# Order of low-part and high-part products, of column blocks and of down products in a SwiGLU loop on TensorE

## The chip, the cores and the metric

The kernel runs on one core of one Trainium2 chip. The metric is the device time of one execution in microseconds (us), of which three runs were taken. Each run's trace also gives a span, from the first to the last instruction of the program.

## What is computed

Two decoder layers over 256 positions of width 1024, all in float32. Each layer is a half-step SwiGLU feed-forward, a mixer of two attention groups, and a second half-step SwiGLU. The change touches only the feed-forwards, of which there are four (two in each of two layers):

```python
def swiglu(t, w_gate, w_up, w_down):
    return (jax.nn.silu(t @ w_gate) * (t @ w_up)) @ w_down
...
    for l in range(DEPTH):
        x = x + 0.5 * swiglu(rmsnorm(x, ffn1_norm[l]), ffn1_w_gate[l], ffn1_w_up[l], ffn1_w_down[l])
...
        x = x + 0.5 * swiglu(rmsnorm(x, ffn2_norm[l]), ffn2_w_gate[l], ffn2_w_up[l], ffn2_w_down[l])
```

The gate and up matrices are 1024 x 2816, the down matrix 2816 x 1024.

## The kernel before

**Split products.** Every float32 number is kept as a high part and a low part, both in a rounded format that TensorE multiplies in one pass. A product is the sum of three: high by high, high by low, low by high. Weights arrive by DMA in halves of 512 KB into a ring of four buffers (`raw`). For each half ScalarE (ACT) writes the high part (`whi`, L555) and VectorE (DVE) the low part (`wlo`, L905). When the low part is done, `split_done` lets SyncE load the next half, and lets TensorE (PE) use this one.

**Units and their slots.** Two halves make a unit. `whi` and `wlo` hold six units, and a unit may be overwritten when TensorE has counted `unit_freed` far enough. The count of each unit comes from the list that `units_in_freed_order` writes out, which repeats by hand the order in which TensorE's code frees them.

**Groups.** A feed-forward runs over 11 groups of 256 inner columns (`NG`), and a group has three units: two of gate and up columns, one of down rows. Group 0 has a form of its own (`up_rows`, one half of the positions after the other, then `transpose_h`). From group 1 on, a unit of columns `c` (0 or 1) is two blocks, `columns(g, c, 0)` for the gate and `columns(g, c, 1)` for up. In a block the weights are the stationary operand. Eight matmuls take `whi` against high and low activations of all 256 positions side by side (512 columns, L1379), and eight take `wlo` against the high activations alone (256 columns, L1386). Both add into one PSUM bank, `UV[c][:, j, :]`. The two sums of a bank are joined on the way to `h`: `gate_copy` (L618) and `gate_sum` (L987), `silu_wide` (L622), `up_copy` (L626) and `up_sum` (L991), `wide_product` (L996). Then `h` is split in two: `h_high` (L630) and `h_low` (L1001), which write buffers of `ht_hi` and `ht_lo` that `wide_h` picks. `h_low` counts `h_w_split`. `down(g, c, t)` then multiplies half `c` of the group's `h` for positions `t` into the accumulators `A[t]`: six matmuls of 512 columns (L1316, L1319, L1320).

**Order.** Nothing is scheduled by a planner: each engine runs its own code in the order written. Groups 2 to 9 run in a loop of two groups (`ffn_step` on TensorE, `ffn_group` on ScalarE and VectorE). Group 1 and group 10 (`last_group`) are written out, and group 10 already has the order of blocks that the change gives to the loop.

**The entry of a feed-forward.** The first block of group 1, `columns(l, f, 1, 0, 0, amid=...)`, has two transposes of `h` (L1371) between its first eight and its second eight matmuls. They wait for `gate_times_up` (L977 on VectorE), which waits for `silu_block` (L610), which waits for the products just ahead of the block.

Of the kernel before, what the change touches and what calls it, by code (L numbers as in the profile page):

```python
# [24 lines left out]
P = 128  # L25
D = 1024
SEQ = 256
# [6 lines left out]
NG = FF // GC  # L34
# [54 lines left out]
def units_in_freed_order():  # L89

    order = []
    for l in range(DEPTH):
        for f in range(2):
            at = l * LU + FFN_AT[f]
            order += [at, at + 1]
            for g in range(1, NG - 1):
                order += [at + 3 * g, at + 3 * g - 1, at + 3 * g + 1]
            order += [at + FFN_UNITS - 3, at + FFN_UNITS - 2, at + FFN_UNITS - 4, at + FFN_UNITS - 1]
            if f == 0:
                order += range(at + FFN_UNITS, at + FFN_UNITS + MIX_UNITS)  # L100
    return order
# [12 lines left out]
def hybrid_trunk(nc, x_in, stream, norm_gains, norm_cols, small_gains, col_gains, rope, out):  # L114
    with ExitStack() as ctx:
        def sb(name, shape, dt=F32):
            return ctx.enter_context(nc.sbuf_tensor(name, shape, dt))

        def pb(name, shape):
            return ctx.enter_context(nc.psum_tensor(name, shape, F32))  # L120
# [12 lines left out]
        acts = sb("acts", [P, 2 * TB, KD, P], F32R)  # L133
        act_hi, act_lo = acts[:, 0:TB], acts[:, TB:2 * TB]
# [51 lines left out]
        UV = [pb(f"UV{t}", [P, 2, 512]) for t in range(TB)]  # L186
# [6 lines left out]
        unit_freed = sem("unit_freed")  # L193
# [31 lines left out]
        h_w_split = sem("h_w_split")  # L225
# [101 lines left out]
        def sub_no(l, f, g, c, i=0):  # L327

            return i * 2 + ((l * 2 + f) * SUBS + (g - 1) * 2 + c + 1)

        def wide_h(g, c):

            at = 2 if g == NG - 1 and c == 1 else c
            return ht_hi[:, at, :, :], ht_lo[:, at, :, :]

        def whi_half(unit, half):
            return whi[:, SLOT[unit], half * HC:(half + 1) * HC]

        def wlo_half(unit, half):
            return wlo[:, SLOT[unit], half * HC:(half + 1) * HC]  # L340
# [207 lines left out]
        def _(act):  # L548
            def split(unit, half, i=0):

                n, freed = half_no(unit, half), freed_before(unit)
                act.wait_ge(raw_landed[n % RAW], i * (16 * 6 // RAW) + 16 * (n // RAW + 1))
                if half == 0 and freed:
                    act.wait_ge(unit_freed, i * 3 + freed)
                act.activation(whi_half(unit, half), raw[:, n % RAW, :], ACT.Copy).then_inc(hi_done, 1)  # L555
# [60 lines left out]
            def gate_copy(l, f, g, c, i=0):  # L616
                act.wait_ge(block_done, 2 * sub_no(l, f, g, c, i) - 1)
                act.activation(gate_b, UV[c][:, 0, SEQ:512], ACT.Copy).then_inc(gate_copied, 1)  # L618
# [5 lines left out]
            def up_copy(l, f, g, c, i=0):  # L624
                act.wait_ge(block_done, 2 * sub_no(l, f, g, c, i))
                act.activation(up_b, UV[c][:, 1, SEQ:512], ACT.Copy).then_inc(up_copied, 1)  # L626

            def h_high(l, f, g, c, i=0):
                act.wait_ge(h_w_ready, sub_no(l, f, g, c, i))
                act.activation(wide_h(g, c)[0], heads(h_w, TB), ACT.Copy).then_inc(h_w_hi_done, 1)  # L630

            def ffn_group(l, f, g, i=0):

                at = l * LU + FFN_AT[f] + 3 * g
                gate_copy(l, f, g, 0, i)
                split(at + 3, 0, i)
                silu_wide(l, f, g, 0, i)
                up_copy(l, f, g, 0, i)
                split(at + 3, 1, i)
                h_high(l, f, g, 0, i)  # L640
                split(at + 4, 0, i)
                gate_copy(l, f, g, 1, i)
                split(at + 4, 1, i)
                silu_wide(l, f, g, 1, i)
                up_copy(l, f, g, 1, i)
                split(at + 5, 0, i)
                h_high(l, f, g, 1, i)
                split(at + 5, 1, i)

            def last_group(l, f):  # L650
# [249 lines left out]
        def _(dve):  # L900
            def split(unit, half, i=0):

                n = half_no(unit, half)
                dve.wait_ge(hi_done, i * 6 + (n + 1))
                dve.tensor_tensor(wlo_half(unit, half), raw[:, n % RAW, :],  # L905
                                  whi_half(unit, half).bitcast(F32), ALU.subtract).then_inc(split_done, 1)
# [78 lines left out]
            def gate_sum(l, f, g, c, i=0):  # L985
                dve.wait_ge(gate_copied, sub_no(l, f, g, c, i))
                dve.tensor_tensor(gate_s, UV[c][:, 0, 0:SEQ], gate_b, ALU.add).then_inc(gate_summed, 1)  # L987

            def up_sum(l, f, g, c, i=0):
                dve.wait_ge(up_copied, sub_no(l, f, g, c, i))  # L990
                dve.tensor_tensor(up_s, UV[c][:, 1, 0:SEQ], up_b, ALU.add).then_inc(up_summed, 1)  # L991

            def wide_product(l, f, g, c, i=0):
                dve.wait_ge(up_summed, sub_no(l, f, g, c, i))
                dve.wait_ge(silu_w_done, sub_no(l, f, g, c, i))
                dve.tensor_tensor(h_w, silu_w, up_s, ALU.mult).then_inc(h_w_ready, 1)  # L996

            def h_low(l, f, g, c, i=0):
                dve.wait_ge(h_w_hi_done, sub_no(l, f, g, c, i))
                hi, lo = wide_h(g, c)  # L1000
                dve.tensor_tensor(lo, heads(h_w, TB), hi.bitcast(F32), ALU.subtract).then_inc(h_w_split, 1)  # L1001

            def ffn_group(l, f, g, i=0):

                at = l * LU + FFN_AT[f] + 3 * g
                gate_sum(l, f, g, 0, i)
                split(at + 3, 0, i)
                up_sum(l, f, g, 0, i)
                split(at + 3, 1, i)
                wide_product(l, f, g, 0, i)  # L1010
                h_low(l, f, g, 0, i)
                split(at + 4, 0, i)
                gate_sum(l, f, g, 1, i)
                split(at + 4, 1, i)
                up_sum(l, f, g, 1, i)
                split(at + 5, 0, i)
                wide_product(l, f, g, 1, i)
                h_low(l, f, g, 1, i)
                split(at + 5, 1, i)

            def last_group(l, f):
# [287 lines left out]
        def _(pe):  # L1309
# [64 lines left out]
            def columns(l, f, g, c, j, i=0, freed=0, amid=None):  # L1374

                unit = l * LU + FFN_AT[f] + 3 * g + c
                half_split(unit, j, i)
                for k in range(KD):
                    last = pe.matmul(UV[c][:, j, :], whi_half(unit, j)[:, k * P:(k + 1) * P], acts[:, :, k, :],  # L1379
                                     start=k == 0, stop=False, skip_group_check=True)  # L1380
                    if k == 0 and freed:
                        last.then_inc(unit_freed, freed)
                if amid:
                    amid()
                for k in range(KD):
                    last = pe.matmul(UV[c][:, j, 0:SEQ], wlo_half(unit, j)[:, k * P:(k + 1) * P], act_hi[:, :, k, :],  # L1386
                                     start=False, stop=k == KD - 1, skip_group_check=True)
                last.then_inc(block_done, 1)

            def down(l, f, g, c, t, i=0, freed=0):  # L1390

                unit = l * LU + FFN_AT[f] + 3 * g + 2
                if g == 0:
                    pe.wait_ge(ht_ready, ffn_no(l, f, t))
                else:
                    pe.wait_ge(h_w_split, sub_no(l, f, g, c, i))
                if t == 0:
                    half_split(unit, c, i)
                hi, lo = wide_h(g, c)
                for n in range(2):  # L1400
                    w = slice(n * 512, (n + 1) * 512)
                    last = product(A[t][:, n, :], hi[:, t, :], lo[:, t, :],
                                   whi_half(unit, c)[:, w], wlo_half(unit, c)[:, w],
                                   g == 0 and c == 0, g == NG - 1 and c == 1, freed if n == 0 else 0)
                    if g == NG - 1 and c == 1:
                        last.then_inc(sum_ready, 1)

            def ffn_step(l, f, g, i=0):

                columns(l, f, g, 0, 0, i)  # L1410
                columns(l, f, g, 0, 1, i)
                down(l, f, g - 1, 1, 0, i, freed=1)
                down(l, f, g - 1, 1, 1, i)
                columns(l, f, g, 1, 0, i, freed=1)
                columns(l, f, g, 1, 1, i)
                down(l, f, g, 0, 0, i, freed=1)
                down(l, f, g, 0, 1, i)

# [394 lines left out]
```

## Time and profile before

| what | value |
|---|---|
| median of three runs | 937.29 us (937.19 to 937.37) |
| span of the profiled execution | 935.2 us |
| median less span | 2.1 us |
| TensorE busy | 922.3 us, 99% of the span |
| TensorE weight loads | 784.0 us, 84% |
| VectorE / ScalarE busy | 624.9 us, 67% / 533.6 us, 57% |
| granted TensorE clock | 9 of 10 or more in all 40 slices of the span |

The profile page gives no time of the profiled execution other than its span, so sums are made on the span, and the 2.1 us around it are taken as they are. Matmuls overlap: a record shows 0.39 us for one of 512 columns, while the next starts 0.23 us later. What a run of them takes is therefore read from start to start.

### The profile page before, as it was taken

The numbers are of one execution on the slowest core, as the hardware profiler recorded it, in microseconds if no ns is written. First come the engines' busy times: TensorE is split into PE (matmuls) and PEld (weight loads), VectorE is DVE, ScalarE is ACT, GpSimd is POOL, SyncE is SP. The second block draws the span as 40 slices with busy tenths as digits, with TensorE's granted clock in tenths as the row PEclk, the third lists the DMA queues.
The fourth block names the chain that finished last, engine by engine and source line by source line (L and its number), as shares of the span: only waits on it lengthen the run. The fifth ranks groups of instructions, "written<-read, shape, count | busy, mean of one in ns | idle before, by whom it ended". The sixth has DMA issues, their size and how long they took to land.

```text
span 935.2 us, 14752 instructions
## 1 busy us (share of the span) xinstructions
PE 922.3 (99%) x4970; PEld 784.0 (84%) x4970; DVE 624.9 (67%) x937; ACT 533.6 (57%) x1034; POOL 74.6 (8%) x159
## 2 busy tenths in 40 slices
PE   7999999999999999999999999999999999999998
PEld 5888888888788888888888888888887888888887
DVE  5766666685887666666676666666858776666663
ACT  7655554566875555554555555555669565555551
POOL 3000000023320000000020000000342100000000
PEclk9999999999999999999999999999999999999999
DMA  7855555551064755555556555555501566555541
GB/s 290 267 184 191 191 185 196 179 184 65 23 223 156 250 183 190 192 189 193 180 160 239 197 183 189 193 189 175 199 1 65 199 207 207 194 185 193 188 157 46
DMA packets 45814, 165.43 MB, mean 177 GB/s; under 512 B 5296, under 2 KB 5296, under 8 KB 45776
## 3 DMA queue, kind: packets, MB, share of 16 engines
q1 hardware_dynamic: 44496, 160.98, 50.2%
q0 software_dynamic: 992, 3.42, 1.2%
q8 instruction: 23, 0.38, 0.2%
q10 hardware_dynamic: 288, 0.54, 0.1%
q14 instruction: 15, 0.12, 0.0%
HBM read 163.86 MB, written 1.05 MB: 176 GB/s over the span
## 4 chain that ended last, share of the span: by engine, by line
PE 92%; DVE 3%; ACT 2%; issue 1%; DMA 1%; DVEq 1%; POOL 0%; SPq 0%; POOLq 0%
PE UV L1379 31%; PE UV L1386 16%; PE A L1316 12%; PE A L1319 11%; PE A L1320 11%; PE UV L1316 2%; PE UV L1320 2%; PE UV L1319 2%; PE UV L1641 1%; PE UV L1331 1%; ACT work L791 1%; DMA raw<-stream 1%; DVE wlo L905 1%; PE UV L1622 1%; PE A L1608 0%
## 5 line engine op out<-in xcount | busy, mean ns | idle before, releaser
L905 DVE TENSOR_TENSOR wlo<-raw,whi 128x1024 fp32r<-128x1024 f32 x304 | 370.5, 1224 | 127.8 <-ACT whi L555 127.3
L555 ACT ACTIVATE whi<-raw 128x1024 fp32r<-128x1024 f32 x304 | 317.0, 1051 | 11.2 <-DMA raw<-stream 11.0
L1379 PE MATMUL UV<-acts,whi 128*128 128x512 f32 x1280 | 318.8, 391 | 0.0
L1379 PEld LDWEIGHTS UV<-acts,whi 128*128 128x128 f32 x1280 | 234.9, 188 | 46.8 <-DVE wlo L905 1.5
L1386 PEld LDWEIGHTS UV<-acts,wlo 128*128 128x128 f32 x1280 | 174.3, 190 | 12.1
L1386 PE MATMUL UV<-acts,wlo 128*128 128x256 f32 x1280 | 178.8, 283 | 0.0
L1316 PE MATMUL A<-whi,ht_hi 128*128 128x512 f32 x352 | 138.2, 392 | 0.0
L1319 PE MATMUL A<-wlo,ht_hi 128*128 128x512 f32 x352 | 137.9, 392 | 0.0
L1320 PE MATMUL A<-whi,ht_lo 128*128 128x512 f32 x352 | 137.0, 389 | 0.0
L630 ACT ACTIVATE ht_hi<-work 128x256 fp32r<-128x256 f32 x80 | 33.4, 418 | 121.9 <-DVE work L996 121.9
L626 ACT ACTIVATE work<-UV 128x256 f32<-128x256 f32 x80 | 30.7, 384 | 88.8 <-PE UV L1386 88.6
L618 ACT ACTIVATE work<-UV 128x256 f32<-128x256 f32 x80 | 30.7, 383 | 87.4 <-PE UV L1386 87.4
L1320 PEld LDWEIGHTS A<-whi,ht_lo 128*128 128x128 f32 x352 | 66.1, 188 | 14.4
L1316 PEld LDWEIGHTS A<-whi,ht_hi 128*128 128x128 f32 x352 | 66.4, 189 | 11.6
L1319 PEld LDWEIGHTS A<-wlo,ht_hi 128*128 128x128 f32 x352 | 66.4, 189 | 10.7
L991 DVE TENSOR_TENSOR work<-UV,work 128x256 f32<-128x256 f32 x80 | 34.0, 425 | 50.5 <-ACT work L626 50.5
L1001 DVE TENSOR_TENSOR ht_lo<-work,ht_hi 128x256 fp32r<-128x256 f32 x80 | 34.0, 425 | 38.7 <-ACT ht_hi L630 38.7
L1316 PE MATMUL A<-whi,acts 128*128 128x512 f32 x136 | 55.2, 406 | 0.0
L459 POOL TENSOR_TENSOR sums<-sums,consts 128x1 f32<-128x1 f32 x12 | 8.7, 722 | 579.5 <-ACT qkn L577 390.6
L1320 PE MATMUL A<-whi,acts 128*128 128x512 f32 x136 | 53.2, 392 | 0.0
L1319 PE MATMUL A<-wlo,acts 128*128 128x512 f32 x136 | 53.1, 390 | 0.0
L987 DVE TENSOR_TENSOR work<-UV,work 128x256 f32<-128x256 f32 x80 | 33.9, 424 | 24.3 <-ACT work L618 24.3
(217 smaller groups left out, 849.6 us busy)
## 6 DMA issues: line engine op xcount, KB each, us to landing
raw<-stream SPq DMA_DIRECT2D x304, 512.0 KB, 3.3
gain<-norm_gains POOLq DMA_DIRECT2D x5, 512.0 KB, 5.7
out<-x SPq DMA_DIRECT2D x4, 256.0 KB, 2.1
sgain<-small_gains POOLq DMA_DIRECT2D x2, 324.0 KB, 4.1
x<-x_in SPq DMA_DIRECT2D x1, 512.0 KB, 3.6
x<-x_in ACTq DMA_DIRECT2D x1, 512.0 KB, 7.5
cs<-rope POOLq DMA_DIRECT2D x1, 128.0 KB, 5.4
cgain<-col_gains POOLq DMA_DIRECT2D x2, 1.0 KB, 4.2
```

Source lines behind the costliest of these rows:

```text
L555: act.activation(whi_half(unit, half), raw[:, n % RAW, :], ACT.Copy).then_inc(hi_done, 1)
L618: act.activation(gate_b, UV[c][:, 0, SEQ:512], ACT.Copy).then_inc(gate_copied, 1)
L630: act.activation(wide_h(g, c)[0], heads(h_w, TB), ACT.Copy).then_inc(h_w_hi_done, 1)
L905: dve.tensor_tensor(wlo_half(unit, half), raw[:, n % RAW, :], whi_half(unit, half).bitcast(F32), ALU.subtract).then_inc(split_done, 1)
L987: dve.tensor_tensor(gate_s, UV[c][:, 0, 0:SEQ], gate_b, ALU.add).then_inc(gate_summed, 1)
L991: dve.tensor_tensor(up_s, UV[c][:, 1, 0:SEQ], up_b, ALU.add).then_inc(up_summed, 1)
L1001: dve.tensor_tensor(lo, heads(h_w, TB), hi.bitcast(F32), ALU.subtract).then_inc(h_w_split, 1)
L1316: first = pe.matmul(dst, hi, w_hi, start=start, stop=False, skip_group_check=True)
L1319: pe.matmul(dst, hi, w_lo, start=False, stop=False, skip_group_check=True)
L1320: return pe.matmul(dst, lo, w_hi, start=False, stop=stop, skip_group_check=True)
L1379: last = pe.matmul(UV[c][:, j, :], whi_half(unit, j)[:, k * P:(k + 1) * P], acts[:, :, k, :], start=k == 0, stop=False, skip_group_check=True)
L1386: last = pe.matmul(UV[c][:, j, 0:SEQ], wlo_half(unit, j)[:, k * P:(k + 1) * P], act_hi[:, :, k, :], start=False, stop=k == KD - 1, skip_gr ...
```

## The change

Three edits go together. In a column block the eight matmuls of 256 columns (`wlo`) now come first and open the accumulation, and the eight of 512 columns (`whi`) follow. In a group of the loop the four column blocks now come one after another, and both down products behind them (the second half of the group before, then the first half of this group); before, one of them stood in the middle. So the second half of `h` lives longer, and it alternates between two buffers by the parity of the group. ScalarE's and VectorE's lists and the order of freed units follow.

```diff
             for g in range(1, NG - 1):
-                order += [at + 3 * g, at + 3 * g - 1, at + 3 * g + 1]
+                order += [at + 3 * g] + ([at + 2, at + 4] if g == 1 else [at + 3 * g + 1, at + 3 * g - 1])
...
-            at = 2 if g == NG - 1 and c == 1 else c
+            at = c * (1 + g % 2)
...
                 h_high(l, f, g, 0, i)
+                gate_copy(l, f, g, 1, i)
                 split(at + 4, 0, i)
-                gate_copy(l, f, g, 1, i)
-                split(at + 4, 1, i)
                 silu_wide(l, f, g, 1, i)
                 up_copy(l, f, g, 1, i)
+                split(at + 4, 1, i)
+                h_high(l, f, g, 1, i)
                 split(at + 5, 0, i)
-                h_high(l, f, g, 1, i)
                 split(at + 5, 1, i)
...
                 for k in range(KD):
-                    last = pe.matmul(UV[c][:, j, :], whi_half(unit, j)[:, k * P:(k + 1) * P], acts[:, :, k, :],
-                                     start=k == 0, stop=False, skip_group_check=True)
+                    low = pe.matmul(UV[c][:, j, 0:SEQ], wlo_half(unit, j)[:, k * P:(k + 1) * P], act_hi[:, :, k, :],
+                                    start=k == 0, stop=False, skip_group_check=True)
                     if k == 0 and freed:
-                        last.then_inc(unit_freed, freed)
+                        low.then_inc(unit_freed, freed)
                 if amid:
                     amid()
                 for k in range(KD):
-                    last = pe.matmul(UV[c][:, j, 0:SEQ], wlo_half(unit, j)[:, k * P:(k + 1) * P], act_hi[:, :, k, :],
+                    last = pe.matmul(UV[c][:, j, :], whi_half(unit, j)[:, k * P:(k + 1) * P], acts[:, :, k, :],
                                      start=False, stop=k == KD - 1, skip_group_check=True)
                 last.then_inc(block_done, 1)
...
                 columns(l, f, g, 0, 0, i)
                 columns(l, f, g, 0, 1, i)
+                pe.wait_ge(h_w_split, sub_no(l, f, g - 1, 1, i))
+                columns(l, f, g, 1, 0, i, freed=1)
+                columns(l, f, g, 1, 1, i)
                 down(l, f, g - 1, 1, 0, i, freed=1)
                 down(l, f, g - 1, 1, 1, i)
-                columns(l, f, g, 1, 0, i, freed=1)
-                columns(l, f, g, 1, 1, i)
                 down(l, f, g, 0, 0, i, freed=1)
                 down(l, f, g, 0, 1, i)
```

**TensorE at the entry of a feed-forward, before.** The rows begin with the last product of group 0; `UV0` and `UV1` are the PSUM banks of the two column units, the row with `ident` is the pair of transposes, the last row opens the first down product.

```order
L1320 MATMUL UV1<-whi,acts 128x512
L1379 MATMUL UV0<-acts,whi 128x512 x8
L1371 MATMUL UV1<-ident,work 128x128 x2
L1386 MATMUL UV0<-acts,wlo 128x256 x8
L1316 MATMUL A0<-whi,ht_hi 128x512
```

The same place after the change (in the changed file L1379 is the `wlo` matmul and L1386 the `whi` one):

```order
L1320 MATMUL UV1<-whi,acts 128x512
L1379 MATMUL UV0<-acts,wlo 128x256 x8
L1371 MATMUL UV1<-ident,work 128x128 x2
L1386 MATMUL UV0<-acts,whi 128x512 x8
L1316 MATMUL A0<-whi,ht_hi 128x512
```

What stands between the last product of group 0 and the transposes changes from eight matmuls of 512 columns to eight of 256.

**TensorE in the first group of the loop, before.** A down product is shown by its first row alone; L1396 is the register work for its wait on `h_w_split`.

```order
L1379 MATMUL UV0<-acts,whi 128x512 x8
L1386 MATMUL UV0<-acts,wlo 128x256 x8
L1396 ISA
L1312 REGISTER_ALU
L1316 MATMUL A0<-whi,ht_hi 128x512
...
L1379 MATMUL UV1<-acts,whi 128x512 x8
L1386 MATMUL UV1<-acts,wlo 128x256 x8
L1396 REGISTER_ALU
L1312 REGISTER_ALU
L1316 MATMUL A0<-whi,ht_hi 128x512
```

The same group after; the row of L1412 belongs to the wait that now stands between the two column units.

```order
L1379 MATMUL UV0<-acts,wlo 128x256 x8
L1386 MATMUL UV0<-acts,whi 128x512 x8
L1412 ISA
L1312 REGISTER_ALU
L1379 MATMUL UV1<-acts,wlo 128x256 x8
L1386 MATMUL UV1<-acts,whi 128x512 x8
L1312 REGISTER_ALU
L1316 MATMUL A0<-whi,ht_hi 128x512
...
L1396 REGISTER_ALU
L1312 REGISTER_ALU
L1316 MATMUL A0<-whi,ht_hi 128x512
```

The down product of the group before moved from between the column units to behind them. The number of matmuls of each kind is the same.

**ScalarE in the first group of the loop, before,** from the split that follows the first `h_high` on; L555 is a split, L618 and L626 are the copies out of `UV1`, L630 is the second `h_high`.

```order
L555 ACTIVATE whi<-raw 128x1024
L617 ISA
L618 ACTIVATE work<-UV1 128x256
L555 ACTIVATE whi<-raw 128x1024
L622 ACTIVATE work<-work 128x256
L626 ACTIVATE work<-UV1 128x256
L554 REGISTER_ALU
L555 ACTIVATE whi<-raw 128x1024
L630 ACTIVATE ht_hi<-work 128x256
L555 ACTIVATE whi<-raw 128x1024
```

The same stretch after:

```order
L617 ISA
L618 ACTIVATE work<-UV1 128x256
L552 REGISTER_ALU
L554 REGISTER_ALU
L555 ACTIVATE whi<-raw 128x1024
L622 ACTIVATE work<-work 128x256
L626 ACTIVATE work<-UV1 128x256
L555 ACTIVATE whi<-raw 128x1024
L630 ACTIVATE ht_hi<-work 128x256
L554 REGISTER_ALU
L555 ACTIVATE whi<-raw 128x1024 x2
```

Three of the four splits moved back behind steps of the second chain, and the last two (the group's down unit) now stand together behind the second `h_high`.

## Rows read from the trace of the kernel before

**Rows 1.** The page's head, TensorE's busy time and its granted clock by slices.

```profile
span 935.2 us, 14752 instructions
PE 922.3 (99%) x4970; PEld 784.0 (84%) x4970; DVE 624.9 (67%) x937; ACT 533.6 (57%) x1034; POOL 74.6 (8%) x159
...
PEclk9999999999999999999999999999999999999999
```

**Rows 2.** Waits of TensorE's weight loads: total us, times, longest.

```profile
PEld UV L1379 <- DVE wlo L905: 1.5, 4, 0.4
...
PEld UV L1371 <- DVE work L977: 0.2, 1, 0.2
```

**Rows 3.** Busy time by stretch: us, PE, PEld, DVE, ACT, POOL, PEclk, DMA share, GB/s.

```profile
330.00:460.00 130.00, 130.00 (x693) 112.26 (x692) 82.73 (x112) 68.45 (x111) 0.00 (x0) 1.00 0.55 190
```

**Rows 4.** Timeline, TensorE in the loop: start us, us, engine, line, operation, tiles, shape, count.

```profile
60.98 1.98 PE L1379 MATMUL UV<-acts,whi 128*128 128x512 f32 x8
62.79 1.12 PE L1386 MATMUL UV<-acts,wlo 128*128 128x256 f32 x8
63.74 2.00 PE L1379 MATMUL UV<-acts,whi 128*128 128x512 f32 x8
65.58 1.11 PE L1386 MATMUL UV<-acts,wlo 128*128 128x256 f32 x8
66.54 0.40 PE L1316 MATMUL A<-whi,ht_hi 128*128 128x512 f32 x1
...
69.28 0.39 PE L1379 MATMUL UV<-acts,whi 128*128 128x512 f32 x1
```

**Rows 5.** Timeline, entry of the first feed-forward, TensorE and VectorE.

```profile
24.67 1.69 PEld L1379 LDWEIGHTS UV<-acts,whi 128*128 128x128 f32 x8 [0.45 <-DVE wlo L905]
24.67 2.11 PE L1379 MATMUL UV<-acts,whi 128*128 128x512 f32 x8
...
25.67 0.41 DVE L977 TENSOR_TENSOR work<-work,UV 128x256 f32<-128x256 f32 x1
...
26.62 0.38 PE L1371 MATMUL UV<-ident,work 128*128 128x128 f32 x2
...
26.76 1.20 PE L1386 MATMUL UV<-acts,wlo 128*128 128x256 f32 x8
...
27.80 0.40 PE L1316 MATMUL A<-whi,ht_hi 128*128 128x512 f32 x1
```

**Rows 6.** The same, entry of the fourth feed-forward.

```profile
760.92 0.41 DVE L977 TENSOR_TENSOR work<-work,UV 128x256 f32<-128x256 f32 x1
...
763.04 0.40 PE L1316 MATMUL A<-whi,ht_hi 128*128 128x512 f32 x1
```

**Rows 7.** Timeline, the first pair of transposes of the first feed-forward.

```profile
20.97 0.42 DVE L977 TENSOR_TENSOR work<-work,UV 128x256 f32<-128x256 f32 x1 [0.90 <-ACT work L610]
...
21.45 0.20 PEld L1371 LDWEIGHTS UV<-ident,work 128*128 128x128 f32 x2 [0.24 <-DVE work L977]
...
21.64 0.48 PE L1316 MATMUL UV<-whi,acts 128*128 128x512 f32 x1
...
21.96 0.39 PE L1319 MATMUL UV<-wlo,acts 128*128 128x512 f32 x1
```

**Rows 8.** Timeline, end of the last feed-forward: the chain of the last half of h.

```profile
923.66 0.40 PE L1316 MATMUL A<-whi,ht_hi 128*128 128x512 f32 x1
923.86 0.38 ACT L626 ACTIVATE work<-UV 128x256 f32<-128x256 f32 x1 [1.50 <-PE UV L1386]
...
925.64 0.42 DVE L1001 TENSOR_TENSOR ht_lo<-work,ht_hi 128x256 fp32r<-128x256 f32 x1 [0.48 <-ACT ht_hi L630]
...
926.19 0.19 PEld L1316 LDWEIGHTS A<-whi,ht_hi 128*128 128x128 f32 x1
```

**Rows 9.** The page's groups of the two splits, and its row of weight loads.

```profile
L905 DVE TENSOR_TENSOR wlo<-raw,whi 128x1024 fp32r<-128x1024 f32 x304 | 370.5, 1224 | 127.8 <-ACT whi L555 127.3
L555 ACT ACTIVATE whi<-raw 128x1024 fp32r<-128x1024 f32 x304 | 317.0, 1051 | 11.2 <-DMA raw<-stream 11.0
...
raw<-stream SPq DMA_DIRECT2D x304, 512.0 KB, 3.3
```

More of the change, by code:

```diff
@@ L1008, in ffn_group @@
                 up_sum(l, f, g, 0, i)
+                wide_product(l, f, g, 0, i)
                 split(at + 3, 1, i)
-                wide_product(l, f, g, 0, i)
                 h_low(l, f, g, 0, i)
+                gate_sum(l, f, g, 1, i)
                 split(at + 4, 0, i)
-                gate_sum(l, f, g, 1, i)
+                up_sum(l, f, g, 1, i)
+                wide_product(l, f, g, 1, i)
                 split(at + 4, 1, i)
-                up_sum(l, f, g, 1, i)
+                h_low(l, f, g, 1, i)
                 split(at + 5, 0, i)
-                wide_product(l, f, g, 1, i)
-                h_low(l, f, g, 1, i)
                 split(at + 5, 1, i)
```

## The prediction

> **What bounds the kernel now.** I read the page first: TensorE is busy 99% of the span, at the full granted clock in every slice, and its weight loads 84% [rows 1]. "Busy" could hide gaps, so the second view is the waits of TensorE and its weight loads. Of all lines that the change touches only two appear there: the block at a feed-forward's entry waited four times for its weights' low part, 1.5 us in all, and the transposes of `h` waited once, 0.2 us [rows 2]. No column block or down product of the loop appears. The third view is a stretch inside a loop: in 130 us TensorE is busy 130 us, while VectorE has 82.7 and ScalarE 68.5 [rows 3]. Fourth, the timeline of one column unit and one down product, from start to start: eight high matmuls take 1.81 us after a down product (60.98 to 62.79) and 1.84 after a run of low ones (63.74 to 65.58), eight low ones 0.95, two blocks 5.56, and the down product 2.74 (66.54 to 69.28) [rows 4]. Nothing stands between them. So the loop is a closed string of matmuls at the full clock, and an order alone can gain there only what changes from one run of matmuls to the next.
>
> **The loop: two orders, one length.** The change keeps each count: per group four runs of high, four of low matmuls and two down products. What it could alter is the seams. One is visible: a run of 512-column matmuls behind a run of low ones takes about 0.03 us more (1.84 against 1.81; the down product 2.74 against 12 x 0.227 = 2.72), and the first low matmul gives 0.01 back [rows 4]. Before, each of the 160 low runs is followed by such a run, of the next block or of a down product. After, each is followed by its own block's high run. Same number of seams, so I put zero. No row shows the seam inside one bank, so its bounds are: it vanishes, -160 x 0.02 = -3.2 us, or it doubles, +3.2. I take zero because the extra 0.03 follows alike whether the next run is high matmuls into a column bank or a down product into `A` [rows 4], so the target seems not to matter.
>
> The new wait on `h_w_split` between the column units asks for the same half of `h` at the same place where the down product asked for it before, so it is no new wait. Behind it, the second half's need moves away: before it had one down product and two blocks (2.74 + 5.5 = 8.3 us) from its block's end to its use, now 11.0. The first half keeps 8.3 us (two blocks and one down product, in the other order).
>
> The chain from a block's end to `h_low`'s end takes 926.06 - 923.66 = 2.4 us with no split in between [rows 8]. In the loop at most two splits on each engine can stand in it, 2 x 1.22 + 2 x 1.05 = 4.6 us if none overlap [rows 9], so 7.0 at worst against 8.3: no wait.
>
> **The weights.** The down unit's slot is now freed as third in the group instead of second, when the first half's down product starts, 13.8 us into a group of 16.6 (four blocks 11.1, one down product 2.7). ScalarE waits for it in front of the last two splits. Queued behind them is the next group's `gate_copy`, due at 16.6 + 2.8 = 19.4; the two splits take 2 x 1.05, so they end near 16.0 and VectorE's near 17.3 [rows 9]. What they made is used a whole group later. SyncE's queue refills a raw buffer when VectorE has split it; the buffers are needed again at the earliest some 6 us later and a load lands in 3.3 us [rows 9]. These are estimates from the rows' durations; I put zero for all of it, and if the 1.7 us of cover were missing in some groups, some tenths of a us.
>
> **The end of a feed-forward.** Group 10 keeps its order. Its last half of `h` is ready at 926.06 and the weight load that needs it starts at 926.19 [rows 8], so the margin is about 0.1 us. The seam moves out of the two down products that cover this chain, and the cover shrinks by 0.03. Still covered: zero; if not, at most 4 x 0.03 = 0.1 us.
>
> **The entry of a feed-forward: here it costs.** Four times, the pair of transposes stands in the middle of the first block. Before, the eight high matmuls ahead of it run from 24.67 to 26.62, and `gate_times_up` ends at 25.67 + 0.41 = 26.08, so the transposes' input is ready 0.5 us early [rows 5]. After, only eight low matmuls stand ahead. A low run that begins behind a hiccup needs about 1.04 us (26.76 to 27.80), so from 24.67, where the block still has to wait for the low weights [rows 2, 5], it ends at 25.71. TensorE then stands still until 26.08 plus the hand-over, 0.4 us, and the high matmuls, which were the cover, come behind.
>
> The price is worked out to the start of the first down product. The nearest row for transposes that wait is the first pair of the same feed-forward: `gate_times_up` ended at 21.39, the weight load followed at 21.45, the next 512-column matmul at 21.64 and the one after at 21.96 [rows 7]. So: 26.08 + 0.05 hand-over = 26.13; + 0.19 to the first high matmul = 26.32; + 1.95 for eight of them with a delayed first, as in 24.67 to 26.62 [rows 5] = 28.27, less 0.01 because this first one takes 0.32, not 0.33. The down product starts at 28.26 against 27.80: **0.46 us**. At the fourth feed-forward: 760.92 + 0.41 + 0.05 + 0.19 + 1.94 = 763.51 against 763.04, 0.47 [rows 6]. The other two repeat it. The down product that follows no longer comes behind a low run, so 0.03 comes back each time. 4 x (0.46 - 0.03) = **+1.7 us**. What follows is the closed string, so nothing absorbs it. Bounds: nothing, if the cover is found elsewhere, and 4 x (0.46 + 0.24), with the wait of rows 7 once more, = 2.8.
>
> Can the high matmuls overtake? In rows 7 the product behind the waiting transposes starts only after them, so no. The Trainium skill, in "TensorE: Matmul & The Clock Gate" (Part 3, "The mechanism"), says the same: matmuls start and end in program order. The same page's table also has a reorder window that pulls weight loads ahead of matmuls in flight; if that let the block fill the gap, the term would be nothing and the time 937.3, which is the third rival below.
>
> **Sum.** 935.2 + 1.7 = 936.9 us of span; with the 2.1 us around it 939.0. I take the profiled execution for a typical one (the three runs lie within 0.2 us), so the median goes from 937.29 to 939.0.
>
> **Rivals.**
> 1. *Slower by far: a low run at a block's head cannot hide its first weight load behind the block's wait.* Before, each block's wait is followed by long matmuls, now by short ones. Price from the stalled block's first step, 0.33 instead of 0.23 (24.67, the run of 1.95 against 1.81): 0.1 us x 160 = 16 us, 955 us; it decides from 0.02 us a block. Against it: the long matmul before the seam gives more cover than the low one did, and a first low matmul shows no delay behind high ones [rows 4].
> 2. *Faster: the seam behind a low run vanishes inside one bank.* -3.2 + 1.7 = -1.5, 935.8 us. For it only that no row shows the case; against it rows 4.
> 3. *The entry costs nothing*, since something fills the gap or `gate_times_up` comes sooner: 937.3 us. Against it: VectorE's list there is unchanged, and it has a split in front of it up to 25.7 [rows 5].
>
> The change also doesn't do what it might: the longer time for the second half of `h` removes no wait, since there was none.
>
> **How the numbers follow.** The forecast, 939.0 us, has 0.72; by itself it spans 938.5 to 939.6 (0.35 to 0.55 us an entry, and some tenths of the loop). Rival 3 has 0.09, rival 2 0.09, rival 1 in all sizes 0.10. The range takes in rivals 2 (most of it) and 3 and the smaller sizes of rival 1: 936.0 to 940.2. About 0.2%, 1.9 us, is what a measurement of this kernel tells from no change. The forecast lies just inside it, at +0.18%; of its 0.72 I give 0.50 to same and 0.22 to slower, since +1.9 us is well within its own span. With the rivals: slower 0.22 + 0.10 = 0.32; same 0.50 + 0.09 + 0.05 = 0.64; faster 0.04, from a seam that gives more than its bound.
>
> **What would show it.** Entry: in TensorE's waits the transposes of `h` (L1371) wait for L977 about 0.4 us at each of four entries, and the first down product starts 3.6 us after its block instead of 3.13. Loop: two column units and two down products still take 16.6 us a group, and no L1379, L1386 or down line joins the list of waits. Chain: the second `h_low` of a group ends some 7 us before its down product. Wrong would be: a group longer or shorter than 16.6 us by over 0.02, a wait for `unit_freed` that reaches TensorE, or transposes that don't wait.

## The result, and the profile after

The changed kernel takes 939.18 us (median of 14 runs, 938.63 to 940.43) against 937.37 us before (14 runs beside them). The ratio is 1.0019, 95% interval 1.0013 to 1.0026: slower by 1.8 us or 0.2%, small, but the interval leaves out 1. The forecast was 939.0.

The page of the changed kernel, its head, TensorE's busy time and its clock, to be set against [rows 1]:

```profile
span 936.9 us, 14752 instructions
PE 923.5 (99%) x4970; PEld 784.8 (84%) x4970; DVE 621.2 (66%) x937; ACT 537.0 (57%) x1034; POOL 74.5 (8%) x159
...
PEclk9999999999999999999999999999999999999999
```

The number of instructions and the clock are the same. The span is 1.7 us longer, but TensorE's busy time only 1.2: some of the loss is time in which TensorE stands, though a span also holds a start-up that varies (see "The span" below).

The waits of its weight loads after, against [rows 2]. In the changed file L1379 is the low (`wlo`) matmul and L1386 the high (`whi`) one:

```profile
PEld UV L1371 <- DVE work L977: 2.1, 5, 0.5
...
PEld UV L1379 <- DVE wlo L905: 1.5, 4, 0.4
```

The block's wait for its weights is the same 1.5 us. The transposes' wait grew from 0.2 us in one place to 2.1 in five. No other line that the change touches has joined the list.

The timeline of the first feed-forward's entry after, against [rows 5]; the last three rows are the fourth feed-forward's, against [rows 6]. The first row is the last product of group 0:

```profile
24.14 0.39 PE L1320 MATMUL UV<-whi,acts 128*128 128x512 f32 x1
...
24.54 1.22 PE L1379 MATMUL UV<-acts,wlo 128*128 128x256 f32 x8
25.54 0.41 DVE L977 TENSOR_TENSOR work<-work,UV 128x256 f32<-128x256 f32 x1
26.01 0.20 PEld L1371 LDWEIGHTS UV<-ident,work 128*128 128x128 f32 x2 [0.45 <-DVE work L977]
26.01 0.44 PE L1371 MATMUL UV<-ident,work 128*128 128x128 f32 x2 [0.25 <-DVE work L977]
...
26.18 1.69 PEld L1386 LDWEIGHTS UV<-acts,whi 128*128 128x128 f32 x8
26.20 2.09 PE L1386 MATMUL UV<-acts,whi 128*128 128x512 f32 x8
...
28.14 0.39 PE L1316 MATMUL A<-whi,ht_hi 128*128 128x512 f32 x1
...
761.13 1.21 PE L1379 MATMUL UV<-acts,wlo 128*128 128x256 f32 x8
762.13 0.41 DVE L977 TENSOR_TENSOR work<-work,UV 128x256 f32<-128x256 f32 x1
...
764.72 0.39 PE L1316 MATMUL A<-whi,ht_hi 128*128 128x512 f32 x1
```

From the block's start to the first down product it is 28.14 - 24.54 = 3.60 us, 3.13 before; at the fourth, 764.72 - 761.13 = 3.59. The low run is over, the product of L977 ends at 25.95, and 0.06 us later the weight load of the transposes starts. Nothing fills the gap: the high run's first weight load starts at 26.18, behind them. TensorE's weight loads wait 0.45 us here and its matmuls 0.25, since the record of the last low matmul reaches to 25.76.

The last product of group 0 in the trace of the kernel before:

```profile
24.26 0.39 PE L1320 MATMUL UV<-whi,acts 128*128 128x512 f32 x1
```

From there to the first down product it was 27.80 - 24.26 = 3.54 us; it is 28.14 - 24.14 = 4.00 now. This measure takes in the wait ahead of the block too, and experiments 4 and 8 need it.

TensorE in the loop after, against [rows 4]: one whole group, of each down product's matmuls only the first shown.

```profile
61.29 1.12 PE L1379 MATMUL UV<-acts,wlo 128*128 128x256 f32 x8
62.24 2.00 PE L1386 MATMUL UV<-acts,whi 128*128 128x512 f32 x8
64.08 1.11 PE L1379 MATMUL UV<-acts,wlo 128*128 128x256 f32 x8
65.03 2.00 PE L1386 MATMUL UV<-acts,whi 128*128 128x512 f32 x8
66.88 1.11 PE L1379 MATMUL UV<-acts,wlo 128*128 128x256 f32 x8
...
72.46 0.39 PE L1316 MATMUL A<-whi,ht_hi 128*128 128x512 f32 x1
...
77.90 1.11 PE L1379 MATMUL UV<-acts,wlo 128*128 128x256 f32 x8
```

In the trace of the kernel before, one whole group behind the row at 60.98 [rows 4] stands this row:

```profile
77.59 1.98 PE L1379 MATMUL UV<-acts,whi 128*128 128x512 f32 x8
```

A group takes 77.90 - 61.29 = 16.61 us, as before (77.59 - 60.98). Every high run now stands behind a low one and takes 1.84 or 1.85, and the two down products take 2.72 each (72.46 to 77.90 is 5.44), where they took 2.74: the seam has moved into the blocks, and the sum has stayed.

ScalarE and VectorE in that group of the changed kernel, its timeline from the second `h_high` on:

```profile
74.00 0.42 ACT L630 ACTIVATE ht_hi<-work 128x256 fp32r<-128x256 f32 x1
...
75.17 0.42 DVE L1001 TENSOR_TENSOR ht_lo<-work,ht_hi 128x256 fp32r<-128x256 f32 x1
75.61 2.01 ACT L555 ACTIVATE whi<-raw 128x1024 fp32r<-128x1024 f32 x2 [1.19 <-PE A L1316]
76.70 2.36 DVE L905 TENSOR_TENSOR wlo<-raw,whi 128x1024 fp32r<-128x1024 f32 x2 [1.11 <-ACT whi L555]
```

The new wait of ScalarE is there: 1.19 us for the freed slot of the down unit, in every group of the loop (32 times in the list of waits, 38.2 us). No delay of TensorE comes of it: the splits end at 77.62 and 79.06, 16.3 and 17.8 us into the group, what waits behind them is not due before 19.4, and the group is no longer than before.

### The profile page after: what moved, and what is told of

It reads as the page before. It is cut to its first block, busy times and chain, and to the rows that moved or that the text cites. A ratio compares the mean times of both kernels' runs of the same rounds, so it can differ in the third digit from the quotient of the medians.

```text
span 936.9 us, 14752 instructions
## 1 busy us (share of the span) xinstructions
PE 923.5 (99%) x4970; PEld 784.8 (84%) x4970; DVE 621.2 (66%) x937; ACT 537.0 (57%) x1034; POOL 74.5 (8%) x159
## 3 DMA queue, kind: packets, MB, share of 16 engines
q0 software_dynamic: 992, 3.42, 1.1%
## 4 chain that ended last, share of the span: by engine, by line
PE 90%; DVE 4%; ACT 3%; issue 1%; DMA 1%; DVEq 1%; POOL 0%; SPq 0%; ACTq 0%
PE UV L1386 31%; PE UV L1379 16%; PE A L1316 11%; PE A L1320 11%; PE A L1319 11%; DVE wlo L905 2%; PE UV L1316 1%; PE UV L1320 1%; PE UV L1319 1%; PE UV L1642 1%; PE UV L1331 1%; ACT work L791 1%; DMA raw<-stream 1%; ACT whi L555 1%; PE UV L1623 1%
## 5 line engine op out<-in xcount | busy, mean ns | idle before, releaser
L555 ACT ACTIVATE whi<-raw 128x1024 fp32r<-128x1024 f32 x304 | 314.6, 1053 | 50.6 <-PE A L1316 38.2
L1386 PE MATMUL UV<-acts,whi 128*128 128x512 f32 x1280 | 320.9, 392 | 0.0
L1386 PEld LDWEIGHTS UV<-acts,whi 128*128 128x128 f32 x1280 | 230.2, 189 | 41.2
L1379 PEld LDWEIGHTS UV<-acts,wlo 128*128 128x128 f32 x1280 | 174.3, 190 | 13.6 <-DVE wlo L905 1.5
L1379 PE MATMUL UV<-acts,wlo 128*128 128x256 f32 x1280 | 178.9, 283 | 0.0
L618 ACT ACTIVATE work<-UV 128x256 f32<-128x256 f32 x80 | 30.6, 383 | 163.4 <-PE UV L1386 163.4
L626 ACT ACTIVATE work<-UV 128x256 f32<-128x256 f32 x80 | 30.7, 384 | 89.7 <-PE UV L1386 89.7
L1316 PE MATMUL UV<-whi,acts 128*128 128x512 f32 (+2 forms) x112 | 41.0, 366 | 2.5 <-DVE acts L953 1.2
L1320 PE MATMUL UV<-whi,acts 128*128 128x512 f32 (+2 forms) x112 | 39.2, 350 | 0.0
```

What stands on the lines that cost most here:

```text
L1316: first = pe.matmul(dst, hi, w_hi, start=start, stop=False, skip_group_check=True)
L1320: return pe.matmul(dst, lo, w_hi, start=False, stop=stop, skip_group_check=True)
L1379: low = pe.matmul(UV[c][:, j, 0:SEQ], wlo_half(unit, j)[:, k * P:(k + 1) * P], act_hi[:, :, k, :], start=k == 0, stop=False, skip_group_ch ...
```

## The experiments

Two theories stood against each other. **Cover:** the loss is the cover that the transposes lost at four entries. **Loop:** the loss comes from the loop, its seams or the order of its groups. All ratios are to the kernel before, run on the same chip beside the experiments (median 937.34 us for the first four, 937.26 for the last four). The changed kernel was not run again beside them; its 939.18 us stands beside a median of 937.37 before, so a difference from it carries some 0.1 us more of doubt. "Seam" means a place where matmuls of 512 columns (wide ones) follow a run of low ones.

**1. The entry high first again.** The changed kernel; only the block with the transposes goes back (`low` and `high` are the two loops of eight matmuls, the argument opens the accumulation).

```diff
+                runs = (low, high) if amid is None else (high, low)
+                runs[0](True)
+                if amid:
+                    amid()
+                runs[1](False)
```

> The changed kernel with one thing undone: the first block of each feed-forward's group 1, the one with the transposes in its middle, runs its high matmuls first again; everything else, the loop included, stays changed. Cover theory (the loss is the lost cover of the transposes, 4 x 0.43 us): the time falls by 1.7 to 1.8 us to that of before, ratio to before 0.9995 to 1.0005, the transposes wait for nothing at three or four of the four entries, and the first down product starts 3.13 us after its block. Loop theory (the loss comes from 160 seams or from the order of the groups): it stays within 0.3 us of the changed kernel, ratio about 1.0019.

Measured: 937.4 us, ratio 1.0001 (0.9992 to 1.001). The transposes wait in one place only, 0.3 us, as before, and the first down product starts 3.12 us after its block (25.40 to 28.52). The whole loss is gone with four of the 160 blocks undone, and the low-first loop with its new order is still in.

**2. The entry low first alone.** The kernel before; only that block changes.

```diff
+                runs = (low, high) if amid is not None else (high, low)
```

> The kernel before with one thing changed: the first block of group 1 runs its low matmuls first; all other blocks and the order of the groups stay as before. Cover theory: all of the loss appears, +1.7 to +1.9 us, ratio 1.0018 to 1.0020, transposes waiting 0.4 to 0.5 us at each of four entries. Loop theory: ratio 1.000, within 0.3 us of before.

Measured: 939.11 us, ratio 1.002 (1.0011 to 1.0029). The transposes' wait is 2.1 us in five places, and the first down product starts 3.60 us after its block (24.50 to 28.10), both as in the changed kernel. The whole loss appears without anything of the loop.

**3. The product ahead of the split.** The changed kernel, with two of VectorE's steps exchanged, so that what the transposes wait for comes sooner.

```diff
                 split(at + 3, 0)
-                split(at + 3, 1)
                 gate_times_up(l, f, 1)
+                split(at + 3, 1)
```

> The changed kernel in which VectorE takes the product that the transposes wait for ahead of one split instead of behind it, so it is ready about 0.5 us sooner; TensorE's order is the changed one. Cover theory: the transposes' wait of about 0.45 us at each entry shrinks to below 0.1, and the time falls by 1.6 to 1.8 us, ratio 1.0000 to 1.0003. Loop theory: no change against the changed kernel, ratio 1.0019.

Measured: 937.04 us, ratio 0.9998 (0.9989 to 1.0008). Its timeline at the first entry:

```profile
24.45 1.22 PE L1379 MATMUL UV<-acts,wlo 128*128 128x256 f32 x8
24.88 0.42 DVE L977 TENSOR_TENSOR work<-work,UV 128x256 f32<-128x256 f32 x1 [0.48 <-ACT work L610]
...
25.51 0.38 PE L1371 MATMUL UV<-ident,work 128*128 128x128 f32 x2
...
27.58 0.39 PE L1316 MATMUL A<-whi,ht_hi 128*128 128x512 f32 x1
```

The product ends at 25.30 instead of 25.95, the transposes run straight behind the low run, and the down product starts 3.13 us after the block, as before the change. The transposes' wait is back to 0.3 us in one place. TensorE's order is the changed one, so the order alone does not make the loss; the late input does. The fall of 2.1 us is a little over the 1.6 to 1.8 expected, which the interval does not tell apart.

**4. No cover at all.** The changed kernel with the transposes ahead of the whole block.

```diff
-                columns(l, f, 1, 0, 0, freed=1, amid=lambda: transpose_h(l, f, 1))
+                transpose_h(l, f, 1)
+                columns(l, f, 1, 0, 0, freed=1)
```

> A dose: the changed kernel with the two transposes ahead of the whole first block, so not even the low matmuls stand ahead of them. Cover theory: the low run of about 1 us moves behind the wait as well, so the first down product starts about 0.95 us later at each entry, +3.8 us on the changed kernel, 943.0 us, ratio 1.0060. Loop theory: at most the wait itself, which is not on the path by this theory, ratio 1.0019 to 1.0025.

Measured: 943.19 us, ratio 1.0062 (1.0048 to 1.0076). The list of waits has 7.6 us for the transposes, up to 1.9 in one place:

```profile
24.22 0.39 PE L1320 MATMUL UV<-whi,acts 128*128 128x512 f32 x1
...
26.10 0.44 PE L1371 MATMUL UV<-ident,work 128*128 128x128 f32 x2 [1.49 <-DVE work L977]
26.29 1.19 PE L1379 MATMUL UV<-acts,wlo 128*128 128x256 f32 x8
27.32 2.00 PE L1386 MATMUL UV<-acts,whi 128*128 128x512 f32 x8
29.16 0.39 PE L1316 MATMUL A<-whi,ht_hi 128*128 128x512 f32 x1
```

The low run, 1.03 us, has moved behind the wait. The high run gives 0.10 of it back, since its first matmul no longer comes straight behind the wait (1.84 us against 1.94). From the last product of group 0 to the down product it is 29.16 - 24.22 = 4.94 us, 0.94 more than in the changed kernel, where 0.95 was expected. The medians differ by 4.0 us, 3.8 expected.

**5. The order of the groups alone.** The changed kernel with high matmuls first in every block, as before; the order of blocks and down products, the buffers and the other engines' lists stay changed. The diff is that of the block, taken back.

> The changed kernel with high matmuls first in every block, as before: what is left of the change is the order of the groups, the buffers and the lists of the other engines. If that part is worth nothing: ratio 0.9995 to 1.0005, 937.3 us. If it gained or lost and the low-first loop hid it by the opposite: ratio off by over 0.0008, some 0.7 us or more either way.

Measured: 937.4 us, ratio 0.9999 (0.999 to 1.0008). That part is worth nothing that the interval, 0.9 us either way, would show. The traces are finer: from the first block of group 1 to the end of the span it takes 935.1 - 24.50 = 910.6 us, 910.5 before, and a group of the loop 16.61 (60.81 to 77.42).

**6. Low runs paired.** This and the next ask what the seams are worth, the term that the prediction had put at zero because their number stays. Here it falls: the gate block runs high first, the up block low first.

```diff
+                runs = (low, high) if j == 1 else (high, low)
```

> The changed kernel, but the gate block runs high first and the up block low first, so two low runs meet and one run of sixteen takes the place of two of eight; the entry block is high first again. 76 of 160 seams from low to high runs disappear. Seam theory (each seam costs about 0.018 us net, 0.026 behind it less 0.008 at the head of the low run): 76 x 0.018 = -1.4 us against before, 935.9 us, ratio 0.9985. If a seam's extra time only makes up for the head of the low run, or grows with its length: ratio 0.9995 to 1.0005.

Measured: 935.79 us, ratio 0.9982 (0.9973 to 0.9991). The four blocks of a group in its timeline (L1389 high, L1381 low):

```profile
62.31 1.98 PE L1389 MATMUL UV<-acts,whi 128*128 128x512 f32 x8
64.13 2.08 PE L1381 MATMUL UV<-acts,wlo 128*128 128x256 f32 x16
66.04 3.82 PE L1389 MATMUL UV<-acts,whi 128*128 128x512 f32 x16
69.69 2.08 PE L1381 MATMUL UV<-acts,wlo 128*128 128x256 f32 x16
71.61 2.00 PE L1389 MATMUL UV<-acts,whi 128*128 128x512 f32 x8
...
78.89 1.98 PE L1389 MATMUL UV<-acts,whi 128*128 128x512 f32 x8
```

Sixteen high matmuls behind sixteen low ones take 3.65 us (66.04 to 69.69), 16 x 0.227 = 3.63 and 0.02 more. The extra time belongs to the seam and does not grow with the run. The group takes 16.58 us instead of 16.61, with two seams fewer.

**7. Seams doubled.** The changed kernel; outside the entries a block runs four low, four high, four low, four high (the argument is now the range of the matmuls).

```diff
+                    low(range(0, 4))
+                    high(range(0, 4))
+                    low(range(4, KD))
+                    high(range(4, KD))
```

> The changed kernel, but each block outside the entries runs four low, four high, four low, four high: twice the seams, with the same matmuls. Seam theory: 156 more at 0.013 to 0.018 us, +2.0 to +2.8 us on the changed kernel, 941.2 to 942.0 us, ratio 1.0041 to 1.0049. If a seam costs nothing net: ratio 1.0019 as the changed kernel.

Measured: 942.14 us, ratio 1.0047 (1.0034 to 1.0061), 3.0 us above the changed kernel for 156 more seams: 0.019 us each, a little over the range that was expected. One group of the loop begins and ends with

```profile
62.98 0.64 PE L1381 MATMUL UV<-acts,wlo 128*128 128x256 f32 x4
...
79.67 0.64 PE L1381 MATMUL UV<-acts,wlo 128*128 128x256 f32 x4
```

It takes 16.69 us, 0.08 more for four more seams, 0.02 each. Experiment 6 gives (937.26 - 935.79) / 76 = 0.019 by the medians, with an interval from 0.011 to 0.033, and 0.02 by its group.

**8. Paired, and the high part early.** Experiment 6, with the exchange of experiment 3, and with the first block's high matmuls waiting for the high part of their weights alone.

```diff
-                half_split(unit, j, i)
+                if amid:
+                    pe.wait_ge(hi_done, half_no(unit, j) + 1)
+                else:
+                    half_split(unit, j, i)
...
                 if amid:
                     amid()
+                    half_split(unit, j, i)
```

> The paired kernel with two more edits at the entry: the high matmuls of the first block wait only for the high part of the weights (the low part is waited for behind the transposes), and VectorE takes the transposes' product ahead of one split. The entry's wait for the low part, 1.5 us over four entries in the list of waits, of which 0.3 us lies under the matmul in flight at each, should go: about 0.2 us an entry. Both theories of the loss agree here, it is a try at a faster kernel: 0.8 us below the paired kernel, 935.1 us, ratio 0.9977; if the wait only moves behind the transposes, no change against the paired kernel.

Measured: 934.67 us, ratio 0.9972 (0.9961 to 0.9982), below both kernels: 2.6 us under the one before, 4.5 under the changed one. The wait for the low part has left the list of waits, and its first entry reads:

```profile
23.92 0.39 PE L1320 MATMUL UV<-whi,acts 128*128 128x512 f32 x1
...
24.15 1.98 PE L1392 MATMUL UV<-acts,whi 128*128 128x512 f32 x8
24.76 0.42 DVE L977 TENSOR_TENSOR work<-work,UV 128x256 f32<-128x256 f32 x1 [0.58 <-ACT work L610]
...
25.97 0.38 PE L1371 MATMUL UV<-ident,work 128*128 128x128 f32 x2
...
26.10 1.19 PE L1384 MATMUL UV<-acts,wlo 128*128 128x256 f32 x8
...
27.13 0.39 PE L1316 MATMUL A<-whi,ht_hi 128*128 128x512 f32 x1
```

From the last product of group 0 to the down product it is 27.13 - 23.92 = 3.21 us, 3.54 before. Of the 0.33, 0.18 lies ahead of the block, which no longer waits for the low part (0.23 against 0.41), and 0.13 in the high run, whose first matmul is no longer held up (1.82 against 1.95). At the other three entries it is 0.20 to 0.21 each (3.42 to 3.21 or 3.22), so all four give 0.9 us; the medians of 6 and 8 differ by 1.1, where 0.8 was expected.

The exchange in VectorE's list was not run apart from the early high part on this base. An estimate from the row of before leaves it little to give: without it the product would end 1.82 us behind the last product of group 0 (26.08 - 24.26), at 25.74, and the transposes start at 25.97.

## Why the prediction was right

**The entry.** Predicted 0.46 us later at each, and the transposes waiting 0.4; measured 3.60 against 3.13 us, 0.47, and a wait of 0.45 of the weight loads. Undone alone it gives all back (1), made alone it costs all (2), with an earlier input it vanishes though the order stays (3), with no cover it grows by nearly the length of the low run (4). This is shown, not only argued.

**The hand-over and the first high matmul,** taken from the first pair of transposes [rows 7]: 0.05 and 0.19 us predicted, 0.06 and 0.19 measured (25.95, 26.01, 26.20). A wait that had happened once, elsewhere in the same trace, priced four that had not.

**The down product behind a high run** gives 0.02 to 0.03 us back (2.72 against 2.74), where 0.03 was predicted. 4 x (0.47 - 0.03) = 1.76 us, and the medians differ by 1.81.

**The span.** It moved by 936.9 - 935.2 = 1.7 as predicted, but by a little luck: the first block starts at 24.54 instead of 24.67, after a start that the change does not touch. From that block's start to the end of the span it is 912.36 against 910.53 us, 1.8 more. In the experiments' profiles that first start lies between 24.15 and 26.09 us where the transposes stand inside the block, so differences of spans are no measure for a tenth of a per cent here; the medians and stretches within the trace are.

**The loop.** Its number of seams was counted as equal and their change as zero, and the group stayed at 16.61 us. Group order alone measures 0.9999 (5), low-first loop and new order together 1.0001 (1). The seam's price that bounded it, 0.02 us each, was confirmed from both sides (6, 7), and inside one bank it is the same as between two (1.84 or 1.85 us for a high run in both kernels). Rival 2 (the seam vanishes inside one bank) is out by that, rival 1 (a low run at the head of a block pays for its first weight load) by (1), rival 3 (the entry is free) by (2).

**The weights and the chain.** The splits of the down unit end 16.3 and 17.8 us into the group where 16.0 and 17.3 were estimated; the second `h_low` ends at 75.59, and TensorE asks for it two down products and two blocks after its blocks' end, at 83.5, so 7.9 us of slack instead of the "some 7". That is the slack at the new wait between the column units. The prediction calls the place the down product, which follows two blocks later still. The end of a feed-forward shows no new wait: its last `h_low` ends at 927.75 and the weight load that needs it starts at 927.84, a margin of 0.09 us, from 0.13, which is the shrinking by 0.03 that was foreseen.

**Same or slower.** At 0.19% the loss lies on the border of 0.2% that the prediction had drawn between the two, and it gave 0.50 to one side and 0.22 to the other. Fourteen runs of each kernel put it between 0.13 and 0.26%, so that there is a loss is beyond doubt, and whether it is called the same or slower depends on where the border is drawn.

## What to carry to other kernels

Where an engine runs without gaps, a reordering cannot win by hiding anything; look for the places where a stretch of its work was the cover for someone else's chain, and measure that cover before shortening it. Here half of a block hid a chain with 0.5 us to spare, the other half was 0.9 us shorter, and the difference, 0.4 us, with some hundredths for the hand-over, is the loss. The cheapest cure was on the other engine: two lines exchanged in VectorE's list gave back what the order had cost, though no more.

Count the seams between kinds of matmuls as well as the matmuls: with the same 2560 of them in these blocks, 76 seams fewer gave 1.5 us and 156 more cost 3.0.

## What the runs showed that was not expected

The seam had been seen in the trace but set to zero in the sum since its number stayed. New was that it adds up, by 0.02 us each over 76 removed and over 156 added, and alike for runs of 4, 8 and 16. The records show where it lies: behind a low run of eight the wide matmuls follow each other after 233, 236, 228, 232 and 231 ns (medians over the 160 runs in the kernel before) and then after 227, while the first low matmul behind a wide run takes 113 ns instead of 120. Its cause stays open: no run tells whether the weight loads, the moving operand or the writes to PSUM make those first five wide matmuls slower.
